# Later loading and later transposing of the old convolution states in a fused decoder layer

### What is the reference?

```python
mod = jax.nn.silu(c) @ w_mod + b_mod                 # six modulation vectors
sh1, sc1, g1, sh2, sc2, g2 = jnp.split(mod[:, None, :], 6, axis=-1)
u = x * (1 + sc1) + sh1
z = u @ w_in
a_val, a_gate, b_gate, c_gate, h, gate_a, gate_b = jnp.split(z, IN_SPLITS, axis=-1)
glu = a_val * jax.nn.sigmoid(a_gate)
ya, new_a = _causal_dwconv(buf_a, glu, conv_a_w)      # buf_a: state_conv_a (8, 30, 2048)
...
yb, new_b = _causal_dwconv(buf_b, c_gate * h, conv_b_w)   # buf_b: state_conv_b (8, 2, 2048)
...
# then w_o, LayerNorm, and PEER: 128 experts per token, gathered from two tables of 16384 rows
```

### What does the change do?

The transfers of the states move from SyncE's queue, where they stood between units of `w_in`, to GpSimd's queue behind the last modulation column. The transposes move from inside the modulation loop (at four of its steps) to its end: part 0 ahead of the last pieces of dense group 0, parts 1 to 3 behind them. VectorE's copies move from between the modulation steps to behind its last piece of work for group 0, ahead of its weights for group 1.

```diff
-STATES_AT = [(4, 1), (4, 3), (5, 2), (6, 2)]
...
-            def load_states(g):
-                col = slice(g * 512, (g + 1) * 512)
-                sp.wait_ge(turned, 6 + 2 * g)
-                sp.dma_start(stARaw[:, :, col], ...).then_inc(loaded_state[g], 16)
-                sp.dma_start(stBRaw[:, col], state_b[:, col]).then_inc(loaded_state[g], 16)
...
-                    if isinstance(g, int) and c == 0 and u >= RING:
-                        load_states(u - RING)
...
+            def load_states(g):
+                col = slice(g * 512, (g + 1) * 512)
+                pool.dma_start(stARaw[:, :, col], ...).then_inc(loaded_state[g], 16)
+                pool.dma_start(stBRaw[:, col], state_b[:, col]).then_inc(loaded_state[g], 16)
+
             for v in range(FIRST * UNITS):
                 first_unit(v)
+            pool.wait_ge(turned, 12)
+            for g in range(NG):
+                load_states(g)
...
-                    if (j, p) in STATES_AT:
-                        turn_states(STATES_AT.index((j, p)))
+            turn_states(0)
             early(3, range(2 * GC))
+            for g in range(1, NG):
+                turn_states(g)
             pe.wait_ge(mod_out, FIRST)
             pe.wait_ge(turned_out, 16)
...
             early_modulate(1)
-            take_states(0)
             split_low_part(0, 1, ybT)
-            take_states(1)
             pre_mod(4)
-            take_states(2)
...
             early_modulate(2)
-            take_states(3)
             split_low_part(0, 2, ybT)
...
             V.tensor_tensor(actL[:, NCH - 2:NCH, :], ...).then_inc(act_lo, 1)
+            for g in range(NG):
+                take_states(g)
```

More of the change, by code:

```diff
@@ L356, in _ @@
             sp.dma_start(xsRaw[:, :], x_sample).then_inc(loaded_x, 16)
-            def load_states(g):
-                col = slice(g * 512, (g + 1) * 512)
-                sp.wait_ge(turned, 6 + 2 * g)
-                sp.dma_start(stARaw[:, :, col], state_a[:, col].rearrange("(h q) d -> q h d", h=2))\
-                    .then_inc(loaded_state[g], 16)
-                sp.dma_start(stBRaw[:, col], state_b[:, col]).then_inc(loaded_state[g], 16)
             def in_group(g, q):
@@ L425, in first_unit @@
                     .then_inc(mod_in[v % FRING], 16)
+            def load_states(g):
+                col = slice(g * 512, (g + 1) * 512)
+                pool.dma_start(stARaw[:, :, col], state_a[:, col].rearrange("(h q) d -> q h d", h=2))\
+                    .then_inc(loaded_state[g], 16)
+                pool.dma_start(stBRaw[:, col], state_b[:, col]).then_inc(loaded_state[g], 16)
             for v in range(FIRST * UNITS):
                 first_unit(v)
+            pool.wait_ge(turned, 12)
+            for g in range(NG):
+                load_states(g)
             pool.wait_ge(mod_pair, FIRST * UNITS // 2)
```

### What does the profiler show before the change?

The page is one execution under the profiler, slowest core; times in us unless marked ns, Lnnn a source line. Parts: engine busy times, 40 slices in busy tenths (PEclk is TensorE's granted clock), DMA queues, the critical chain, the costliest instruction groups (busy, mean ns, idle before and its releaser), DMA issues.

```text
span 2802.0 us, 38250 instructions
## 1 busy us (share of the span) xinstructions
PE 2362.9 (84%) x14360; PEld 1684.1 (60%) x14360; DVE 1740.6 (62%) x3168; ACT 647.6 (23%) x911; POOL 856.2 (31%) x804
## 2 busy tenths in 40 slices
PE   5899999999999999989787777777777777777775
PEld 4799999999998999979632222222222322222222
DVE  2358669669698564557655655555665755555545
ACT  1232333333333453354420011111100101111001
POOL 3212110110110000002545544554344544455442
PEclk9899999999999999999999999999999999999998
DMA  9988785775765555527999999999999999999996
GB/s 332 319 301 282 236 285 191 244 259 193 264 225 169 187 174 183 180 89 253 358 421 421 421 422 421 422 422 422 422 422 420 397 421 421 421 422 422 421 422 285
DMA packets 211061, 910.30 MB, mean 325 GB/s; under 512 B 19010, under 2 KB 19010, under 8 KB 136066
## 3 DMA queue, kind: packets, MB, share of 16 engines
q0 software_dynamic: 112448, 713.35, 63.0%
q1 hardware_dynamic: 98472, 194.98, 21.3%
HBM read 902.09 MB, written 7.86 MB: 325 GB/s over the span
## 4 chain that ended last, share of the span: by engine, by line
PE 47%; DMA 36%; DVE 9%; issue 5%; POOL 2%; ACT 1%; POOLq 0%; DVEq 0%; ACTq 0%; SPq 0%
DMA vRing<-in_peer_v,idxV 22%; PE ps L619 12%; PE ps L623 12%; PE ps L621 12%; DMA uRow<-in_peer_u,idxU 9%; PE ps L872 6%; DMA modRing<-in_w_mod 3%; PE ps L643 2%; DVE uRow L1797 2%; DVE acc L1427 1%; DVE wL L1338 1%; PE ps L598 1%; POOL uRow L482 1%; DMA uRow<-in_peer_v,idxV 1%; POOL vRing L489 1%
## 5 line engine op out<-in xcount | busy, mean ns | idle before, releaser
L872 PE MATMUL ps<-vRing,diag 128*128 128x512 f32 x2176 | 1007.0, 606 | 351.2 <-DMA vRing<-in_peer_v,idxV 328.5
L872 PEld LDWEIGHTS ps<-vRing,diag 128*128 128x128 f32 x2176 | 395.3, 191 | 958.2 <-issue 842.2
L619 PE MATMUL ps<-actH,wH 128*128 128x288 f32 x2816 | 845.1, 300 | 9.8 <-DVE actL L1309 4.4
L621 PE MATMUL ps<-actL,wH 128*128 128x288 f32 x2816 | 832.6, 296 | 0.0
L623 PE MATMUL ps<-actH,wL 128*128 128x288 f32 x2816 | 829.9, 295 | 0.0
L1338 DVE TENSOR_TENSOR wL<-raw,wH 128x1024 fp32r<-128x1024 f32 x352 | 428.1, 1222 | 334.4 <-ACT wH L919 333.1
L619 PEld LDWEIGHTS ps<-actH,wH 128*128 128x128 f32 x2816 | 529.4, 188 | 25.0 <-issue 16.9
L919 ACT ACTIVATE wH<-raw 128x1024 fp32r<-128x1024 f32 x352 | 372.3, 1060 | 710.1 <-PE ps L623 615.9
L623 PEld LDWEIGHTS ps<-actH,wL 128*128 128x128 f32 x2816 | 532.0, 189 | 0.0
L621 PEld LDWEIGHTS ps<-actL,wH 128*128 128x128 f32 x2816 | 530.6, 188 | 0.1
L489 POOL DMA_INDIRECT vRing<-in_peer_v,idxV x272 | 329.4, 1211 | 484.2 <-PE ps L872 443.1
(11 more groups left out here) (235 smaller groups left out, 1079.5 us busy)
## 6 DMA issues: line engine op xcount, KB each, us to landing
raw<-in_w_in SPq DMA_DIRECT2D x224, 512.0 KB, 4.4
restRing<-in_w_mod POOLq DMA_DIRECT2D x128, 512.0 KB, 7.0
modRing<-in_w_mod POOLq DMA_DIRECT2D x64, 512.0 KB, 8.6
raw<-in_w_b_out SPq DMA_DIRECT2D x32, 512.0 KB, 3.8
raw<-in_w_a_out SPq DMA_DIRECT2D x32, 512.0 KB, 4.3
raw<-in_w_o SPq DMA_DIRECT2D x32, 512.0 KB, 3.9
raw<-in_w_q SPq DMA_DIRECT2D x32, 512.0 KB, 4.6
uRow<-in_peer_u,idxU POOLq DMA_INDIRECT x288, 16.4
```

Source lines behind the costliest of these rows:

```text
L619: nc.tensor.matmul(out, wh, actH[:, kc, :], start=(kc == 0), stop=False, skip_group_check=True)
L621: nc.tensor.matmul(out, wh, actL[:, kc, :], start=False, stop=False, skip_group_check=True)
L872: mm = nc.tensor.matmul(ps[:, 4 + n, :], diag[:, k, :], vRing[:, k % 4, n * 512:(n + 1) * 512], start=(first and k == 0), stop=True, skip_ ...
```

### How long did it take before?

| | |
|---|---|
| median of 3 runs | 2809.38 us (2803.91 to 2813.14) |
| profiled execution, its own time | 2803.77 us |
| its span, mean granted TensorE clock | 2802.0 us, 0.985 |
| TensorE (PE) busy | 2362.9 us, 84% |
| VectorE (DVE) busy | 1740.6 us, 62% |
| ScalarE (ACT) busy | 647.6 us, 23% |
| chain that ended last | PE 47%, DMA 36%, DVE 9%, issue 5% |

### What was predicted before the run?

DMA engines were taken to bound the modulation stage up to about 128 us, with the chain on TensorE behind it. 14.5 us added less 6.5 removed made 8 us, taken as 7.5 us slower: 2817 us, range 2808 to 2824.

### What happened to the run time?

New time over old: 1.0017, so close to no change.

| | before | after |
|---|---|---|
| median | 2808.63 us (12 runs, 2803.91 to 2813.14) | 2812.24 us (12 runs, 2809.51 to 2816.77) |
| profiled execution, its own time | 2803.77 us | 2812.74 us |
| its span, mean granted clock | 2802.0 us, 0.985 | 2810.9 us, 0.985 |
| PE, DVE, ACT busy | 2362.9, 1740.6, 647.6 us | 2364.6, 1740.9, 647.9 us |

The ratio after to before is 1.0017, 95% interval [1.0009, 1.0024]: slower by 4.8 us (2.5 to 6.7), within the 0.3% bound. The engines' work is the same; only its order differs.

The account below looks back on a forecast made before the run.

Parts of the forecast that it names:

- loss of 7.5 us: Whole kernel: the net slowdown taken, set below the summed 8 us in case the stream runs faster without the states' transfers.
- group 1's first weights: Ahead of dense group 1: VectorE prepares these weights only behind the last copy, an estimated 1.5 us more.
- The gain in the modulation stage: Modulation stage: 2.1 MB leave the stream ahead of the last column, 5.5 to 6.1 us; with the transposes 6.5 us taken.
- named only as a possibility: Modulation stream: without the states' small transfers it may run faster, making the loss somewhat less than 8 us.
- That the transposes leave the loop: Modulation loop: taking out transposes of 3.04 and 1.92 us a part adds little while the transfers are the bound.
- no price behind the last column: Behind the last modulation column: the prediction's sum has no term for the moved transfers of the states.
- The transposes of the first part: Ahead of the last early pieces: they fit into TensorE's wait for the last modulation.
- The three rounds: Behind the early pieces: parts 1 to 3 transposed and copied in turn, 3.6 to 4.8 us each, 11 to 14 us together.
- The lower clock at the start of group 1: Dense group 1: the dense product may start at the lower clock, perhaps 1 us.
- The strongest way to another outcome: Modulation ring: 8.8 us of transposes held it back; columns end 14 us earlier, rounds take 11 us, about 2806 us; faster 0.08.
- the forecast's own sum: Whole kernel: 14.5 us added less 6.5 us removed, 8 us slower at most likely.

### Why was the prediction right, and where its terms were off?

It forecast a small loss, 2817 us in a range of 2808 to 2824 and most likely within 0.3%; measured were 2812.24 us after 2808.63, a ratio of 1.0017 [1.0009, 1.0024]. The mechanism was the forecast's: a shorter modulation stage against transposes and copies that now stand in the open. Its loss of 7.5 us was about 3 us too large, and its gain came out near the trace's by luck.

The main cause, shown: the change brings the modulation stage to its end earlier (the last pieces of group 0 start at 126.95 us instead of 134.22, so 7.27 us), but then three parts of the old states are transposed by TensorE and copied out by VectorE, one after the other over one pair of PSUM banks, between these pieces and dense group 1. That takes 13.98 us in which TensorE does nothing else, and group 1 begins at the lower clock. With two pairs of banks, so that a part need not wait for the copy of the one just before it, the 13.98 us fell to 8.78 and the time to 2808.11 us, which is not to be told from the kernel before (ratio 1.0001 [0.9992, 1.0010]). So 5.2 of the 13.98 us are the handing to and fro on one pair of banks (3.2 us of TensorE's waits, and 2.0 us by which the transposes took longer at the lower clock); the other 8.78 are the transposes themselves, the last copy and group 1's first weights.

Point by point:

- The gain in the modulation stage was forecast at 6.5 us, and the trace has 7.27. The forecast took 5.5 to 6.1 us of it from the 2.1 MB of the states at 343 to 383 GB/s, the rest from transposes that leave the loop. Taking the transfers out of the kernel before, with the transposes left in the loop, brought these last pieces of group 0 (the early pieces) 4.82 us sooner (129.40 us) and the time 8.6 us down (2799.33 us). The states also slow the stream while they are in it, which the forecast named only as a possibility: from 60 to 80 us it ran at 325 GB/s with them, at 386 after the change and at 387 with the transfers left out altogether.
- That the transposes leave the loop was to add little while the transfers are the bound. That is right as long as the transfers stay: with the transfers early and only the transposes late, the early pieces came no sooner (135.61 us) and the kernel took 2823.25 us, 15.3 us more than before. But with the transfers left out, the same step brought the early pieces 5.05 us sooner (129.40 us with the transposes in the loop, 124.35 with them at its end), for TensorE, busy for 20.00 of 20 us from 80 to 100 us, was then the bound. By the traces the two halves of the change are worth more together than one by one. The times point the same way (moving the transposes costs 15.3 us with the transfers early, 10.9 without them, 2799.33 to 2810.18), but they spread too widely to settle it.
- The forecast gave the transfers no price behind the last column, and there they have one. From 116 to 120 us the DMA engines, full, moved 262 GB/s with them against 381 without, and TensorE waited 3.10 us instead of 1.06 for the last columns. Leaving the transfers out brought the early pieces 2.60 us sooner; a second trace of the same transfers, in the kernel with two pairs of banks, makes it 1.3.
- So the gain of 7.27 us is 4.82 + 5.05 - 2.60, where the forecast had about 6, less than 1, and nothing. That its 6.5 came so near is luck: errors of opposite sign that nearly cancel, as far as one trace of each kernel tells.
- The transposes of the first part were to fit into a wait of TensorE ahead of the last pieces of group 0, and did: TensorE stood for 0.15 us there, where it had stood for 2.28 us.
- The three rounds, each the transposes and the copy of one part, were forecast at 11 to 14 us, with 0.3 us for the two handovers of each, and group 1's first weights at 1.5 us. Measured were 12.62 us (133.61 to 146.23) and 1.36, together the 13.98. TensorE stood for 1.60 us at each handover, 1.42 of them the copy. The three stretches of transposes took 1.93, 2.88 and 3.28 us: the clock fell during the second one, when TensorE had done 1.93 us of transposes and stood for 1.60 us since its last dense work.
- The lower clock at the start of group 1 was forecast at perhaps 1 us. The shift between the two kernels grows from 6.71 us at the start of group 1 (147.59 - 140.88) to 8.64 at the first modulation columns of group 2, so 1.9 us. TensorE had been idle 2.73 us; its first pieces took 0.24 us each, where later ones take 0.13. The Trainium skill, TensorE: Matmul & The Clock Gate, "What's actually happening", names two levels, 1.2 and 2.4 GHz. The trace agrees, with a granted clock of 0.50, the lower level, from 140 to 150 us.
- The strongest way to another outcome was that the transposes in the loop hold back the modulation columns, so that the stage ends 14 us earlier and the rounds take 11. It did not come: 7.27 and 12.62.

By the traces the terms sum to a loss of 8.64 us (13.98 + 1.93 - 7.27), close to the 8 us of the forecast's own sum, yet the timed loss is 4.8 us (2.5 to 6.7). The traces are single executions. The one of the kernel before took 2803.77 us, at the fast end of that kernel's runs (2803.91 to 2813.14), and in all five other kernels the shift against it at group 2 is 1.6 to 5.0 us above the difference of the medians. So differences against this one trace come out too large as losses and too small as gains. In which stage that execution was short stays open: the early pieces differ by 1.3 us between two traces of the same program up to there, and all that follows the first modulation columns of group 2 by up to 4.5 us among the six traces. Which term of the forecast was too large by the 3 us is therefore not shown.

### What carries over to other kernels?

When work is moved out of a stage that is bound by transfers, price it where it lands: 12 transposes and a copy a part, which cost nothing in the loop while the transfers were the bound, cost over 4 us a part between two dense stages, since each round waits for the other engine. If it must land there, give it a second pair of banks (13.98 to 8.78 us here). Measure the halves of such a move apart as well as together: here the transfers and the transposes shared one stage, and by the traces moving the transposes gained nothing there until the transfers were gone. And where single traces are compared, ask first how far two traces of the same program lie apart (1.3 us here).

### What was unexpected of the hardware?

The states' transfers (120 partitions by two rows of 2 KB, and 16 partitions by one) cost the stream far more than their bytes. Put behind the last modulation column, they ran at a full DMA share (1.03 to 1.06 from 116 to 128 us) while the rate was 233 to 262 GB/s; from 116 to 120 us, where without them the last columns still streamed, that was 262 against 381 GB/s. Put into the modulation stage, they held it at 325 GB/s against 387 (60 to 80 us). Why they are slow was not tried. Being issued behind the last column on the same queue did not keep them out of that column's way either: TensorE's wait for its last pair was 3.10 and 2.70 us in two traces with them, 1.06 without. The Trainium skill, DMA: Bandwidth & Descriptors, "Issuing engines are not separate DMA queues", says that transfers of all queues run on the same 16 engines and interleave. The trace agrees as far as the shared rate goes, for it fell with the states on SyncE's queue (325 against 387 GB/s) and with them on GpSimd's (262 against 381) alike.
